# RWKV-7 layer on eight cores: column tiles for keys' attention times values, whole-array products at the inverse's last level

## What was changed

`rhs_k` issues each head's product as two, one for each half of the 128 tokens, each with 64 columns of weights and its own 64 output partitions. At level 64, `u64` and `wT64` take whole 128x128 operands, as the lower levels do, instead of the 64x64 quarters. (`w64` is never computed.) What reads their results is as before.

```diff
                         for h in range(GH):
-                            T.matmul(b[:, h, :], att_k[g][:, h, :],
-                                     vals[i % 2][:, g * GP + h // 2, (h % 2) * HD:(h % 2 + 1) * HD],
-                                     start=(h == 0), stop=False, skip_group_check=True)
+                            for tokens in (first, second):
+                                T.matmul(b[tokens, h, :], att_k[g][:, h, tokens],
+                                         vals[i % 2][:, g * GP + h // 2, (h % 2) * HD:(h % 2 + 1) * HD],
+                                         start=(h == 0), stop=False, skip_group_check=True)
                         return
...
                         for h in range(GH):
-                            if m == LEVELS[-1]:
-                                mm = T.matmul(out[second, h, :], m16[g][i % 2][first, h, second], t16[g][first, h, first],
-                                              start=True, stop=True)
-                            else:
-                                mm = T.matmul(out[:, h, :], m16[g][i % 2][:, h, :], halves(t16[g][:, h, :], m, 0),
-                                              start=True, stop=True)
+                            mm = T.matmul(out[:, h, :], m16[g][i % 2][:, h, :], halves(t16[g][:, h, :], m, 0),
+                                          start=True, stop=True)
                         mm.then_inc(filled[INV][g], 1)
...
                             left, right = (u16[g], table) if part else (table, u16[g])
-                            if m == LEVELS[-1]:
-                                mm = T.matmul(out[first, h, :], left[second, h, first], right[second, h, second],
-                                              start=True, stop=True)
-                            elif name == f"w{LEVELS[-2]}":
+                            if name == f"w{LEVELS[-2]}":
                                 mm = T.matmul(out[:, h, 0:m], left[:, h, :], right[:, h, 0:m], start=True, stop=True)
                             else:
                                 mm = T.matmul(out[:, h, :], left[:, h, :], halves(right[:, h, :], m, part), start=True, stop=True)
```

## The program it belongs to

```python
def rwkv7_step(state, inp):
    r, w, k, v, a, b = inp
    sa = jnp.einsum('bhij,bhj->bhi', state, a)
    state = state * w[:, :, None, :] + sa[..., None] * b[:, :, None, :] + v[..., None] * k[:, :, None, :]
    y = jnp.einsum('bhij,bhj->bhi', state, r)
    return state, y
...
    xs = (seq_major(r_h), seq_major(heads(decay)), seq_major(k_h), seq_major(v_h),
          seq_major(-kk), seq_major(kk * a_h))
    _, y = lax.scan(rwkv7_step, jnp.zeros((B, H, N, N), f32), xs)
```

## The kernel as it stood

| | |
|---|---|
| time, median of 3 runs | 1484.49 us (1480.28 to 1519.09) |
| profiled execution, time and span of its slowest core | 1484.5 us |
| spans of the eight cores | 1469.5 to 1484.5 us |
| TensorE busy, whole span | 1356.7 us (91%) |
| TensorE busy from 700 to 1000 us, inside the recurrence | 292.26 of 300 us, granted clock 0.98 |
| VectorE, ScalarE, GpSimd busy in that stretch | 211.84, 202.94, 138.18 us |
| one pass there (L1882 at 805.05 us, again at 819.15) | 14.10 us |
| start of a whole-array group of eight to the next group (L1851 at 807.54, L1954 at 807.77) | 0.23 us |
| VectorE, from att_k at 799.81 to the end of att_b at 803.95 | four instructions back to back; GpSimd's tT starts at 804.02 |

### One profiled run, no edit

How to read it: one execution, slowest core, us unless ns; L and a number is a source line. 1 busy time by engine, 2 the same in 40 slices (tenths; PEclk the granted TensorE clock), 3 DMA queues, 4 the chain that set the end, 5 groups by cost and what they waited for, 6 DMA issues and landing times. The chain is left out here.

```text
span 1484.5 us, 37209 instructions; the slowest of 8 cores (1469.5 to 1484.5 us)
## 1 busy us (share of the span) xinstructions
PE 1356.7 (91%) x15301; PEld 1213.4 (82%) x15301; DVE 979.1 (66%) x1510; ACT 796.4 (54%) x1439; POOL 553.5 (37%) x484
## 2 busy tenths in 40 slices
PE   1799899989989999976999999999999999999996
PEld 1788888878877788875889999999997777999996
DVE  5338876786798725145657677776776645777776
ACT  3357676666665421332667776667665424544444
POOL 2013322331464421634343544544534320244432
PEclk9999999999999999996999999999999999999999
DMA  5525542443467753265152222122311108365550
GB/s 143 98 56 111 132 107 69 115 121 94 131 153 195 196 153 125 78 186 191 52 187 88 66 82 83 64 89 71 119 59 38 45 30 223 93 181 173 170 171 29
DMA packets 152053, 169.55 MB, mean 114 GB/s; under 512 B 8830, under 2 KB 134990, under 8 KB 151886
## 3 DMA queue, kind: packets, MB, share of 16 engines
q1 hardware_dynamic: 151886, 167.18, 39.6%
HBM read 115.11 MB, written 52.04 MB: 113 GB/s over the span
## 5 line engine op out<-in xcount | busy, mean ns | idle before, releaser
L1750 DVE CAST_PREDICATED t<-masks_memory,bank_inv 128x512 f16<-128x512 uint32 x128 | 91.2, 712 | 95.6 <-PE bank_inv L1949 90.0
L1691 ACT ACTIVATE u<-bank_inv 128x512 f16<-128x512 f32 (+1 forms) x192 | 111.3, 598 | 78.5 <-PE bank_inv L1930 76.3
L574 POOL TENSOR_TENSOR arena<-arena 128x256 f32<-128x256 f32 x64 | 50.6, 791 | 239.1 <-ACT arena L715 214.2
L2150 POOL TENSOR_TENSOR w_split<-w_raw,w_split 128x1024 fp32r<-128x1024 f32 x22 | 77.6, 3529 | 161.9 <-ACT w_split L2266 161.9
L1070 PE MATMUL pK<-mix_even,weights 128*128 128x256 f32 x768 | 117.0, 304 | 14.9 <-issue 14.9
L1070 PE MATMUL pK<-mix_odd,weights 128*128 128x256 f32 x768 | 120.1, 309 | 0.9 <-POOL mix_odd L583 0.9
L1070 PEld LDWEIGHTS pK<-mix_even,weights 128*128 128x128 f32 x768 | 104.6, 197 | 18.6 <-issue 15.2
L1070 PEld LDWEIGHTS pK<-mix_odd,weights 128*128 128x128 f32 x768 | 106.6, 200 | 5.2 <-POOL mix_odd L583 1.1
L1591 POOL TENSOR_TENSOR x_sum<-x 128x512 f32<-128x512 bf16 x32 | 37.0, 1156 | 197.3 <-ACT x L1691 197.3
L1579 POOL TENSOR_TENSOR tT<-att_b,masks_memory 128x1024 f16<-128x1024 f32 x32 | 76.1, 2377 | 53.7 <-DVE att_b L1808 53.7
L1750 DVE CAST_PREDICATED tT<-masks_memory,bank_inv 128x512 f16<-128x512 uint32 x128 | 90.0, 703 | 4.4 <-PE bank_inv L1949 2.9
(11 more groups left out here) (314 smaller groups left out, 3897.4 us busy)
## 6 DMA issues: line engine op xcount, KB each, us to landing
scratch_rows<-arena SPq DMA_DIRECT2D x64, 386.0 KB, 4.0
w_raw<-in_ffn_w_in_dram SPq DMA_DIRECT2D x44, 512.0 KB, 5.2
first_rows<-scratch_rows SPq DMA_DIRECT2D x16, 772.0 KB, 4.8
rows<-scratch_rows SPq DMA_DIRECT2D x16, 772.0 KB, 5.4
w_raw<-in_ffn_w_out_dram SPq DMA_DIRECT2D x22, 512.0 KB, 6.2
xb<-in_x_dram SPq DMA_DIRECT2D x8, 1024.0 KB, 11.2
y_normed<-y_both SPq DMA_DIRECT2D x8, 1024.0 KB, 11.3
y_both<-y_normed SPq DMA_DIRECT2D x7, 1028.0 KB, 9.4
```

The source lines that it names most:

```text
L574: G.tensor_tensor(out_rows[i][:, :, SA:SA + C], kk[i][:, :].rearrange("q (c t) -> q c t", t=C), ex[i][:, PRE, :, 0:C], ALU.mult).then_inc( ...
L1691: nc.scalar.activation(out, in_, ACT.Copy, scale=scale).then_inc(took["act"][chain_of[name]][g], 1)
L1750: V.copy_predicated(halves_of_heads(table, m, part), halves(mask.bitcast(u32), m, part).unsqueeze(1).to_broadcast([P, GH, HC // m, m]), b. ...
L2150: nc.gpsimd.tensor_tensor(split(f % 2, LO, OUT), raw[slot(f)][:, OUT, :], split(f % 2, HI, OUT).bitcast(f32), ALU.subtract).then_inc(w_lo_ ...
```

## On the chip

Change in run time: -1.2%.

| | before | after |
|---|---|---|
| time, median | 1487.36 us (1480.28 to 1519.09, 4 runs) | 1467.44 us (1464.49 to 1470.26, 4 runs) |
| ratio after / before | | 0.9876, 95% interval 0.9849 to 0.9903 |
| profiled execution, span of its slowest core | 1484.5 us (core 7) | 1468.5 us (core 2) |
| recurrence, first to last `attend`, median of the 8 cores | 529.0 us (528.6 to 531.0) | 514.2 us (512.6 to 516.6) |

The kernel is 1.24% faster; the predicted time was 1468 us. The ratio compares only executions in which neither half of the chip ran at a lower granted clock (1519.09 us is left out), so it is not the quotient of the two medians, and for the run with wT64 alone put back, in which cores 4 and 5 did (0.949 and 0.951), cores 0 to 3 are read. The recurrence, the only part that the diff touches, gave 14.8 us. The ratio stands for 14 to 22 us, so the two agree at its lower end.

A forecast was written before the change was run, and what follows sets the result against it. TensorE, busy 292 of 300 us, was taken to pace the recurrence: 0.62 + 0.24 + 0.12 = 0.98 us a pass, less 0.50 returned as waiting, leaves 0.48, 15 to 17 us in all: 1468 us, between 1453 and 1482.

The forecast's parts named there:

- the 15 to 17 predicted: Whole recurrence: 0.48 us saved in each of 32 passes, 15 to 17 us in all.
- the split product: Keys' attention times values: 1.81 us becomes 1.19, priced by the same-shaped state update, saving 0.62 us a pass.
- 0.1 us for changing the tile shape: Entry to keys' attention times values: an estimated cost added to the state update's 1.09 us.
- The strongest way to the other side: Two tiles sharing one moving operand may not overlap: 1.7 us more a pass, about 1530 us; slower by over 2%: 0.04.
- 0.24 us for wT64 and 0.12 us for u64: Level 64 on the whole array: savings a pass on TensorE's stream, including gaps on entry.
- 0.98 us a pass off the stream: TensorE's stream: split product and level 64 together, 31 us for 32 passes before any wait.
- gave 0.50 back as a wait: Of 0.86 us cut between `attend` for att_k and the state's reader, 0.36 fits the slack, 0.50 returns.
- treated all 32 passes as alike with 0.48: Recurrence: every pass gains the same 0.48 us after the wait is counted.
- a wait for tT or z: TensorE behind VectorE's and GpSimd's unshortened chain: the 0.50 us beyond the slack comes back there.
- read at z as 0.36 us: Slack at the spread state: GpSimd finishes at 807.41, TensorE reads at 807.77, so 0.36 us can be absorbed.

## Looking back

### Why the prediction was right, and where a step missed

The prediction was 1468 us; the median is 1467.44 us, 1.24% below before (0.9876, interval 0.9849 to 0.9903), and 14.8 us of that are measured in the recurrence itself, against the 15 to 17 predicted. The recurrence is 32 passes, each one chunk of 128 tokens for one group of eight heads. The last four also compute the outputs for the core's own tokens and take 20 to 27 us each; the steady ones before them took 14.11 us and take 13.70.

**The main cause: two column tiles work side by side.** The prediction priced the split product at 1.09 us by the state update, which has the same shape, instead of 1.81 us, plus 0.1 us for changing the tile shape. Measured, with 64 columns of weights an instruction in place of 128: 1.08 us from start to the next group where nothing waits, and 0.09 us on entry (the group ahead starts 0.34 us before instead of 0.25). Put in alone, this part of the change takes the steady pass from 14.11 to 13.83 us and the recurrence from 529.0 to 520.5 us. It needs the alternation: with all first halves issued before all second halves the same 32 instructions took 1.84 us, and the kernel was back at 0.9991 of before. The strongest way to the other side, that tiles with one moving operand would not overlap, is refuted. It was also priced too high: it kept 0.11 us an instruction and ended at 1530 us, but without overlap an instruction with 64 columns takes 57 ns and the kernel stays where it was. The Trainium skill says in "TensorEngine Tiling (Array Packing)", section "Key Properties", that different tiles can load weights and multiply in parallel, and that changing the tiling mode drains the engine. The trace agrees with the first, with 1.08 against 1.84 us; for the second it shows about 0.1 us at a change of shape, not what it consists of.

**Small tiles at level 64 cost more than the whole array.** The prediction gave 0.24 us for wT64 and 0.12 us for u64, read from gaps between groups. On TensorE's stream the sum is right: eight whole-array products start 0.23 us before the next group, eight 64x64 ones 0.37, and the last four passes, where TensorE has most work of its own, got 0.38 us shorter each with this part alone. The split between the two is not shown: with wT64 alone put back on small tiles, the last four passes got only 0.12 us longer each.

**That not all arrives.** The prediction took 0.98 us a pass off the stream and gave 0.50 back as a wait. In the 27 steady intervals 0.41 us arrived and in the last four 1.0 us each, all of the stream's saving; it treated all 32 passes as alike with 0.48, which came to nearly the same sum. That waits make up the difference in the steady ones is shown from both sides: with half of keys' attention times values left out, the pass stayed at 13.69 us and the wait for GpSimd's tT (masked att_b in float16, the start of the inverse) grew from 0.25 to 0.71 us; with VectorE's copy att_b ahead of tT made for half of the heads, that wait vanished and the pass fell to 13.50 us with TensorE's work as it was.

**The step that missed: where the time comes back.** The prediction put all 0.50 us on "a wait for tT or z", and counted wT64's 0.24 us as cut from the stream ahead of it. TensorE's idle time for tT is 0.25 us (0.33 from start to start, 1.41 us instead of 1.08 to the next group), and z, the spread state, costs 0.02 at most. Another 0.22 us of idle time is a wait for ScalarE's copy u, in front of the second group behind wT64, and it eats what wT64 gave: from the product of u to its reader it is 1.10 us with small tiles, with the whole array, and before the change. With wT64 alone put back the steady pass stayed at 13.70 us. I had looked at slack only on GpSimd's side, and not for the nearest dependency that spans the shortened group. In the prediction's sum this costs nothing, since whatever was cut beyond the slack came back; what sets the gain is the slack. It was read at z as 0.36 us. tT, which TensorE reads first, had about 0.33, and 0.31 arrived there (from `attend` to the transposes 7.95 or 7.96 us instead of 8.26); u64 and its neighbours gave the other 0.10. So the steady passes gave 27 x 0.07 = 1.9 us less than predicted and the last four 4 x 0.52 = 2.1 us more, and that these two cancel is luck.

What stays open: level 64 alone measured 0.9919 (0.9867 to 0.9971), which is 4 to 20 us, while its passes explain 5 us; the times' intervals are too wide to tell 5 from 11, and I trust the passes. With att_b made for half of the heads, the group behind the transposes starts 0.05 us after ScalarE's u ends; that ScalarE is the next limit is read from the trace and not tested.

### What to carry to other kernels

A float32 product with 128 columns of weights and a short moving operand (64 columns here) was worth splitting into two 64-column tiles, issued alternately: 1.81 us became 1.08 for the same work, and one tile after the other it was 1.84. In a pipeline whose groups stand end to end, price a saving per stage, and for each shortened group look for the nearest result that is asked for before it and read behind it: here one of 1.10 us through ScalarE swallowed 0.24 us of it whole. An engine that is 97% busy, as TensorE was in the recurrence, may still have only a few tenths of a microsecond of slack before another chain sets the pace.

### What the runs showed of the hardware

- Pace of float32 instructions with 64 moving columns: 16 with 128 columns of weights took 1.81 us (113 ns each), 32 with 64 columns on one tile after the other 1.84 us (57 ns), 32 alternating between two tiles 1.08 us (34 ns). The first two go with the number of weight columns. Twice as many moving columns change little: eight float32 instructions with 128 columns of weights and 128 moving are 122 ns apart (L1954 at 807.77 us to L1949 at 808.75, before the change). The Trainium skill gives the time of a weight load as columns / 1.2 ns, whatever the rows, in "TensorE: Matmul & The Clock Gate", section "LDWEIGHTS (loading the stationary operand)"; an estimate from that is 107 and 53 ns, near the 113 and 57 measured, so the load of weights seems to set the pace there. That is a reading of the spacing, not tested by itself.
- In float16 a group of eight with 128 columns of weights takes 0.23 us to the next, and eight on 64x64 tiles 0.37. Using the quarter of the operands that isn't zero saved nothing.
- Twice as many products and weight loads of half the width cost next to nothing: with no overlap between the tiles, 32 instructions took 1.84 us where 16 had taken 1.81.
- A reader on TensorE that waits for ScalarE's u starts 0.05 or 0.06 us after u ends, also where the profile shows no idle time, as before the change. A result without slack can be found by that gap.
